# A hybrid decoder block on eight cores: another order of the weight units in the rounds, and rooms of the attention that join the load ring at other points

## The edit

1. In F0 and V the pattern becomes two round units, four others; in F1 and K two round units, eight others. In F0 the w1k and w1v units are among the others. The number of units and their work stay as they are. What was placed "at" a unit stays there; turns of the own blocks move to the next round unit by the same rule as before.
2. The rooms that the attention's queries and keys occupied join the ring at the units at which they are last read (mb3.0, mb3.4), and one is used once at I.5 after mb2.3. The passing slots are now eight, for pa0.0 to pa1.3, besides that at I.5.
3. pe, w2 and b2 are loaded by SP after unit 8, g_post and x_own by POOL after pa1.3. Two semaphores are shared. The tile o_by_token (OT) moves to the room of att_lo.

```diff
@@ -61,10 +61,10 @@
 ROUNDS = (
     ("C", ("qa0",), (0, 0, 1, 1, 1, 1, 2, 2)),
-    ("F0", ("qa1", "w1k", "w1v"), (2, 2, 2, 2, 2, 2, 2, 2)),
-    ("F1", ("sg0", "sg1", "ma0", "ma1"), (4, 4, 4, 4, 4, 4, 4, 4)),
-    ("K", ("qb0", "qb1", "ma2", "ma3"), (4, 4, 4, 4, 4, 4, 4, 4)),
-    ("V", ("mb0", "mb1"), (2, 2, 2, 2, 2, 2, 2, 2)),
+    ("F0", ("qa1", "w1k", "w1v"), (0, 4, 0, 4, 0, 4, 0, 4)),
+    ("F1", ("sg0", "sg1", "ma0", "ma1"), (0, 8, 0, 8, 0, 8, 0, 8)),
+    ("K", ("qb0", "qb1", "ma2", "ma3"), (0, 8, 0, 8, 0, 8, 0, 8)),
+    ("V", ("mb0", "mb1"), (0, 4, 0, 4, 0, 4, 0, 4)),
 )
@@ -162,42 +162,55 @@
 X_FREE = ("V", 7)
 HEADS_FREE, Y_FREE = ("X", 0), ("I", 15)
-FIRST_PASSING = ("pa2", 2)
+QUERIES_FREE, KEYS_FREE, LAST_KEYS_FREE = ("mb3", 4), ("mb2", 3), ("mb3", 0)
...
-SMALL_LOADS = 12
+SMALL_LOADS = [16] * 12 + [48, 4]
...
+RING_GROWS = (
+    (X_FREE, [48 + 4 * r for r in range(16)]),
+    (LAST_KEYS_FREE, [Z_AT + 44]),
+    (QUERIES_FREE, [Z_AT + 48, 121, Z_AT + 68]),
+    (HEADS_FREE, [Z_AT + 72]),
+    (Y_FREE, [0, 4, 8, 112]),
+)
+
+PASSING = (
+    (("I", 5), KEYS_FREE, [Z_AT + 28]),
+    (("pa0", 0), HEADS_FREE, [Z_AT + kb for kb in (36, 40, 52, 56, 60)]),
+    (("pa1", 1), QUERIES_FREE, [Z_AT + 4]),
+    (("pa1", 2), HEADS_FREE, [Z_AT + 28, Z_AT + 32]),
+)
...
-    for reader, places in ((X_FREE, [48 + 4 * r for r in range(16)]),
-                           (HEADS_FREE, [121] + [Z_AT + kb for kb in (44, 48, 68, 72)]),
-                           (Y_FREE, [0, 4, 8, 112])):
+    for reader, places in RING_GROWS:
...
-    passing = [len(slot_at) + n for n in range(6)]
-    slot_at += [Z_AT + kb for kb in (28, 32, 36, 40, 52, 56)]
+    for kb in sorted({kb for first, reader, places in PASSING for kb in places}):
+        freed_by[len(slot_at)] = next(AT[reader] for first, reader, places in PASSING if kb in places)
+        slot_at.append(kb)
+    for first, reader, places in PASSING:
+        pinned.update({AT[first] + n: slot_at.index(kb) for n, kb in enumerate(places)})
...
-        if 0 <= u - AT[FIRST_PASSING] < len(passing):
-            r = passing[u - AT[FIRST_PASSING]]
+        if u in pinned:
+            r = pinned[u]
...
-        OT = z("o_by_token", [P, T], F32, 60)
+        OT = z("o_by_token", [P, T], F32, 26)
...
@@ -487,6 +502,9 @@
                     sp.dma_start(con[:], consts).then_inc(con_in, 16)
                     sp.dma_start(wgf[:], w_gate).then_inc(wg_in, 16)
+                    sp.dma_start(pe2[:], pe).then_inc(cmp_in, 16)
+                    sp.dma_start(w2s[:], w2).then_inc(cmp_in, 16)
+                    sp.dma_start(b2s[:], b2).then_inc(cmp_in, 16)
...
         def _(pool):
-            pool.dma_start(pe2[:], pe).then_inc(cmp_in, 16)
-            pool.dma_start(w2s[:], w2).then_inc(cmp_in, 16)
-            pool.dma_start(b2s[:], b2).then_inc(cmp_in, 16)
...
-            wait_unit(pool, AT[FIRST_PASSING] + 1)
+            wait_unit(pool, AT["pa1", 3])
             pool.dma_start(GP[0:1], g_post).then_inc(gains_in, 16)
-            wait_unit(pool, AT[FIRST_PASSING] + 3)
             pool.dma_start(XR[:], x_own).then_inc(xr_in, 16)
```

More of the change, by code:

```diff
@@ L169 @@
     0, 128, 256, 384, 832, 864, 896, 904, 912, 944, 976, 980)
-SMALL_LOADS = 12
+SMALL_LOADS = [16] * 12 + [48, 4]
 FIRST_TWO, LAST_TWO = AT["pa0", 0], len(STREAM) - 3
+RING_GROWS = (
[11 more added lines that the diff above has]
+)
 def plan_slots():
     slot_at = [4 * (SPLIT_RING + r) for r in range(RAW_BASE)]
-    handed_back = {}
-    for reader, places in ((X_FREE, [48 + 4 * r for r in range(16)]),
-                           (HEADS_FREE, [121] + [Z_AT + kb for kb in (44, 48, 68, 72)]),
-                           (Y_FREE, [0, 4, 8, 112])):
+    handed_back, pinned, freed_by = {}, {}, {}
+    for reader, places in RING_GROWS:
         handed_back[AT[reader]] = list(range(len(slot_at), len(slot_at) + len(places)))
+        freed_by.update({r: AT[reader] for r in handed_back[AT[reader]]})
         slot_at += places
-    passing = [len(slot_at) + n for n in range(6)]
-    slot_at += [Z_AT + kb for kb in (28, 32, 36, 40, 52, 56)]
-    slot_of, before, use_of, lands = [], [], [], []
-    last, uses = {}, {RAW_BASE + n: 1 for n in range(SMALL_LOADS)}
+    for kb in sorted({kb for first, reader, places in PASSING for kb in places}):
[3 more added lines that the diff above has]
+        pinned.update({AT[first] + n: slot_at.index(kb) for n, kb in enumerate(places)})
+    slot_of, before, landed_at, lands = [], [], [], []
+    last, reached = {}, {RAW_BASE + n: count for n, count in enumerate(SMALL_LOADS)}
     ring = list(range(RAW_BASE))
-    freed_by = {r: reader for reader, slots in handed_back.items() for r in slots}
-    freed_by.update({r: AT[HEADS_FREE] for r in passing})
     for u in range(len(STREAM)):
@@ L208, in plan_slots @@
             lands.append(r - 1)
-            use_of.append(use_of[u - 1])
+            landed_at.append(landed_at[u - 1])
         else:
-            uses[r] = uses.get(r, 0) + 1
+            reached[r] = reached.get(r, 0) + 16
             lands.append(r)
-            use_of.append(uses[r])
+            landed_at.append(reached[r])
         last[r] = u
-    return slot_at, slot_of, before, use_of, lands, freed_by
-SLOT_AT, SLOT_OF, BEFORE, USE_OF, LANDS, FREED_BY = plan_slots()
+    return slot_at, slot_of, before, landed_at, lands, freed_by
+SLOT_AT, SLOT_OF, BEFORE, LANDED_AT, LANDS, FREED_BY = plan_slots()
 def with_next(u):
@@ L233, in at @@
             return nc.alloc_sbuf_tensor_at(name, shape, dt, offset=base + int(kb * KB))
-        slot_at, slot_of, before, use_of, lands, freed_by = SLOT_AT, SLOT_OF, BEFORE, USE_OF, LANDS, FREED_BY
+        slot_at, slot_of, before, landed_at, lands, freed_by = SLOT_AT, SLOT_OF, BEFORE, LANDED_AT, LANDS, FREED_BY
         raw, low, two = [], [], {}
@@ L379, in hybrid_block @@
         vec_in, con_in, cmp_in, kd_kcs_in = (sem(n) for n in ("vec_in", "con_in", "cmp_in", "kd_then_kcs_in"))
-        small_loads = [(s, 1) for s in x_in] + [(wg_in, 1), (mask_in_s, 1), (vec_in, 1), (con_in, 1)]
-        assert len(small_loads) == SMALL_LOADS
-        landed = [sem(f"unit_landed{r}") for r in range(RAW_BASE)] + [s for s, loads in small_loads]
+        rdiag_ready = sem("rdiag_ready")
+        small_loads = x_in + [wg_in, mask_in_s, vec_in, con_in, cmp_in, rdiag_ready]
+        assert len(small_loads) == len(SMALL_LOADS)
+        landed = [sem(f"unit_landed{r}") for r in range(RAW_BASE)] + small_loads
         landed += [sem(f"unit_landed{r}") for r in range(len(landed), len(slot_at))]
@@ L389, in hybrid_block @@
             "const_ok", "x_hi_ready", "x_lo_ready", "xo_ready", "sq_done", "ssum_ready", "sums_done", "std_ready", "rstd_ready"))
-        rdiag_ready, rrow_done, rrow_ready = sem("rdiag_ready"), sem("rrow_done"), sem("rrow_ready")
+        rrow_done, rrow_ready = sem("rrow_done"), sem("rrow_ready")
         lb_shifted, lb_exp = sem("lb_shifted"), sem("lb_exp")
@@ L683, in project @@
             def project(u, d):
-                pe_.wait_ge(landed[lands[u]], 16 * use_of[u])
+                pe_.wait_ge(landed[lands[u]], landed_at[u])
                 pe_.wait_ge(yf_ready, d + 1)
@@ L1064, in split_hi @@
                     act.wait_ge(unit_done, SPLIT_UNITS[n - SPLIT_RING] + 1)
-                act.wait_ge(landed[r], 16 * use_of[u])
+                act.wait_ge(landed[r], landed_at[u])
                 act_fn(whi[n % SPLIT_RING][:], raw[r], ACT.Copy).then_inc(hi_ready, 1)
```

## What the kernel has to compute

```python
h = x
mix = hybrid_mixer(rms_norm(h, pre_mix_g), w_in, ...)
h = h + rms_norm(mix, post_mix_g)
ff = (silu(n @ w_gate) * (n @ w_up)) @ w_down      # n = rms_norm(h, pre_ffn_g), inner width 5632
out = h + rms_norm(ff, post_ffn_g)
```

## Where the time went without the edit

| what | value |
|---|---|
| median of 3 runs | 961.88 us (960.85 to 963.88) |
| profiled execution | 972.53 us, span 970.7 us on core 1, the slowest |
| spans of the eight cores | 964.1 to 970.7 us |
| busy, share of the span | PE 88%, VectorE 26%, ScalarE 21%, POOL 3% |
| read by DMA | 275 MB a core, 284 GB/s over the span |
| loads | 250 of 512 KB and 127 of 1 MB from SP |

### One profiled run, no edit

How to read it: one execution, slowest core, us unless ns; L and a number is a source line. 1 busy time by engine, 2 the same in 40 slices (tenths; PEclk the granted TensorE clock), 3 DMA queues, 4 the chain that set the end, 5 groups by cost and what they waited for, 6 DMA issues and landing times.

```text
span 970.7 us, 11072 instructions; the slowest of 8 cores (964.1 to 970.7 us)
## 1 busy us (share of the span) xinstructions
PE 852.7 (88%) x4411; PEld 447.6 (46%) x4411; DVE 254.1 (26%) x434; ACT 204.2 (21%) x325; POOL 28.9 (3%) x29
## 2 busy tenths in 40 slices
PE   7999999999999999999998999997767777666765
PEld 6766785656666665566663343332222222211111
DVE  5656443322536534451123020000000000000001
ACT  3624342113132233454220121010000001000000
POOL 5400000000000000000000000000000000000000
PEclk8999999999999999899999899999999899999999
DMA  8948668989986557959999999999999999999994
GB/s 277 304 148 248 189 191 225 277 288 283 259 251 216 195 191 240 336 188 278 334 332 333 323 335 336 335 335 335 333 339 337 335 336 334 333 335 340 330 335 158
DMA packets 59282, 277.33 MB, mean 286 GB/s; under 512 B 6736, under 2 KB 6784, under 8 KB 42912
## 3 DMA queue, kind: packets, MB, share of 16 engines
q1 hardware_dynamic: 58512, 274.37, 87.4%
q0 software_dynamic: 720, 2.26, 0.9%
HBM read 275.03 MB, written 0.52 MB: 284 GB/s over the span
## 4 chain that ended last, share of the span: by engine, by line
PE 49%; DMA 32%; DVE 1%; ACT 1%; issue 1%; DVEq 0%; SPq 0%; ACTq 0%
PE ps L551 48%; DMA w_raw<-in_w 32%; PE ps L604 1%; DVEq L1416 0%; ACT w_hi L1066 0%; DVE y L1831 0%; DVE own_out L1785 0%; ACT own_out L1336 0%; ACT own_out L1103 0%; SPq L480 0%; DVE merge_gates_first L1787 0%; DVE w_lo L1421 0%; ACT junk L1212 0%; PE ps L783 0%; DVE h L1752 0%
## 5 line engine op out<-in xcount | busy, mean ns | idle before, releaser
L551 PE MATMUL ps<-w_raw,h_gained 128*64 128x512 f32 x704 | 174.5, 628 | 48.3 <-DMA w_raw<-in_w 48.1
L551 PE MATMUL ps<-w_raw,hidden 128*64 128x512 f32 x352 | 90.3, 624 | 42.9 <-DMA w_raw<-in_w 42.6
L551 PEld LDWEIGHTS ps<-w_raw,h_gained 128*64 128x64 f32 x704 | 46.4, 141 | 157.0 <-DMA w_raw<-in_w 81.1
L1421 DVE TENSOR_TENSOR w_lo<-w_raw,w_hi 128x1024 fp32r<-128x1024 f32 x56 | 71.7, 1282 | 157.5 <-ACT w_hi L1066 157.2
L551 PE MATMUL ps<-w_raw,own_x 128*64 128x512 f32 x448 | 108.7, 608 | 0.0
L551 PE MATMUL ps<-x_hi,w_hi 128*128 128x512 f32 x256 | 104.5, 414 | 4.6 <-ACT w_hi L1066 3.8
L551 PE MATMUL ps<-x_lo,w_hi 128*128 128x512 f32 x256 | 99.8, 395 | 0.0
L551 PE MATMUL ps<-x_hi,w_lo 128*128 128x512 f32 x256 | 98.8, 390 | 0.0
L1066 ACT ACTIVATE w_hi<-w_raw 128x1024 fp32r<-128x1024 f32 x56 | 59.3, 1058 | 161.5 <-DMA w_raw<-in_w 139.5
L551 PEld LDWEIGHTS ps<-w_raw,hidden 128*64 128x64 f32 x352 | 23.3, 140 | 106.8 <-DMA w_raw<-in_w 70.1
L551 PEld LDWEIGHTS ps<-x_hi,w_hi 128*128 128x128 f32 x256 | 49.0, 192 | 31.1 <-issue 15.1
(11 more groups left out here) (293 smaller groups left out, 863.6 us busy)
## 6 DMA issues: line engine op xcount, KB each, us to landing
w_raw<-in_w SPq DMA_DIRECT2D x127, 1024.0 KB, 27.8
w_raw<-in_w SPq DMA_DIRECT2D x250, 512.0 KB, 8.1
x_in<-in_x_t SPq DMA_DIRECT2D x8, 512.0 KB, 14.6
w_raw<-in_x_tok SPq DMA_DIRECT2D x8, 512.0 KB, 15.3
cmp_in_k<-cmp_in_k POOLq DMA_DIRECT2D x2, 256.0 KB, 5.9
cmp_in_v<-cmp_in_v POOLq DMA_DIRECT2D x2, 256.0 KB, 7.8
rope_k<-in_rope_k POOLq DMA_DIRECT2D x1, 512.0 KB, 6.6
x_own<-in_x_own POOLq DMA_DIRECT2D x1, 512.0 KB, 9.9
```

Source lines behind the costliest of these rows:

```text
L551: return nc.tensor.matmul(o, l, r, start=start, stop=stop, skip_group_check=True)
L1421: tt(low[r], raw[r], whi[p][:].bitcast(F32), SUB).then_inc(lo_ready, 1)
```

## A guess before measuring

Matrix engine was taken to bound the first half, weight bytes the second. Gains of 6.5 (ring) and 2.75 (5.3 - 3.4 + 1.55 - 0.7) sum to 9.25 us, from 961.88 to 952.6 us; range 945.5 to 959.5.

## Timing with the edit

New time over old: 0.9943, so faster.

The changed kernel takes 957.53 us (median of 8 runs, 957.22 to 958.25), the kernel before 962.56 beside it: ratio 0.9943, 95% interval 0.993 to 0.9956, so 5.0 us faster. The forecast was 952.6 with a range of 945.5 to 959.5. The side is right and the time lies in the range, but the gain is little more than half of the 9.25 us that I summed up, and under the 6 to 13 us to which I had given my 0.54. It lies in the 3 to 6 us of rival (a), which had 957.1 and a chance of 0.17.

What follows compares the result with a forecast made beforehand.

Steps and rivals of the forecast that it cites:

- rival (a): Ring's lead given back: queue dry at 242 and again at 256, gain 3 to 6 us, 957.1 us, chance 0.17.
- The frame: Whole kernel: matrix engine paces the first half, bytes the second; time is DMA's last idle moment plus remaining bytes at 336 GB/s.
- Part 1: Ring grows sooner, filling the 9.9 us DMA hole before X.0: 6.5 us gained, bounds 3.5 and 7.8.
- The five units: Loads asked for by the end of X.0: 189 instead of 184, worth 5 x 1.56 = 7.8 us of transfers.
- nothing is lost on that stretch as long as the queue never runs dry: Up to position 241: lead larger than before or equal, so no loss; the queue may run dry once, at 242.
- my two rates: Load pace up to position 241: 1.56 us a unit at 336 GB/s, or 1.69 at 311 GB/s up to 507 us.
- Part 2: Rounds F0 to V: 14 fewer runs of other units between round units, 0.38 us each, 5.3 us gained.
- Part 3: F1, K and V.0: eight round units wait up to 0.84 us each for their load, costing 3.4 of 0 to 6.7 us.
- Rival (b): Late round units in the rounds end slower: 965.3 us, or 979 with clock drops; needs average wait 1.6 us; chance 0.09.
- Smaller parts: Two waits vanish, 1.55 us gained, including 1.1 for cmp_out_v; adjacent score steps lose 0.7; moved loads and side work count nothing.
- Rival (d): Order makes no difference: the hole fills but eight cores at once get less each; 2.75 us at best, chance 0.08.

Runs made afterwards that it cites:

- e9_grow: Old order and the six passing slots of before, only the ring's rooms joining sooner, against the kernel before: 966.98 us, ratio 1.0011.
- e11_order2: New order alone, ring growth and passing slots of before, against the kernel before, on the third chip: 963.03 us, ratio 0.9969.
- e12_after2: The whole changed kernel measured again, against the kernel before, on the third chip: 961.05 us, ratio 0.9955.
- third group: Four kernels on one chip against the kernel before: rooms sooner alone 1.0011, passing sooner alone 0.9975, order alone 0.9969, whole change 0.9955.
- first measurement: The changed kernel against the kernel before, both profiled: 957.53 us beside 962.56, ratio 0.9943.
- first group: Four kernels on one chip against the kernel before: order alone 1.003, ring with old order 0.9968, change with six or eight later passing slots 1.0055, 1.0039.
- e1_order: New order alone, ring growth and passing slots of before, against the kernel before, on the first chip: 969.32 us, ratio 1.003.

## Review

### Why the prediction was right, and where its size failed

**The frame** was right. The second half runs at DMA shares of 1.00 and 338 GB/s, the chain ends in loads from 657.73 us on, and what moves the end is DMA's idle time before that, plus what the matrix engine gains ahead of it.

**Part 1, taken as 6.5 us with bounds of 3.5 and 7.8, is the step that failed.** All parts of the ring together, growth and passing, gave 3.1 and 2.8 us with the old order, less than my worst case. The five units did leave five places sooner, as computed, which is worth 7.8 us; but 5.1 us of idle time came back after X.0 (table above), where I had allowed for 1.3. What failed is the sentence "nothing is lost on that stretch as long as the queue never runs dry", after which I looked for a dry queue at 242 only. I had compared the lead with the lead before, and not the pace of the requests with the pace of the bytes. Where a load waits for a unit a fixed number of places back, requests come at the matrix engine's pace: in e9_grow every 1.87 us while DMA takes 1.56, and a head start of 8 us was down to 1.6 sixteen units later. In the changed kernel the passing slots from pa0.0 on put off that moment, and it comes later: on core 6 positions 209 to 235 are asked for from 461.74 to 504.75 us, 1.65 us a unit. In the mean of the eight cores 3.3 of the 5.1 us lie ahead of the issue of position 241, where I had put nothing, and 1.8 between it and the first loads behind it. The queue ran dry ahead of 242 on three of the eight cores only: DMA lost time while loads were still in flight. The moment at 242 itself came nearly as computed: on core 6 a queue dry for 1.2 us at the issue and DMA idle for about 3 us in 507 to 535, within the 1 to 6 us given. Between the landings of 190 and 241 a unit took (522.38 - 440.90) / 51 = 1.60 us there and 1.64 in the mean of the cores, between my two rates of 1.56 and 1.69.

**Part 2, 14 x 0.38 = 5.3 us.** The unit price was right, the count was not. Counted from the end of one unit to the end of the next, a run of eight in F1 and K takes 1.04 + 7 x 0.86 us, and the second round unit of a pair without other work takes 5.44 us where it took 5.63. But the second of a pair often has side work, and some of that runs in 64 columns. Before it stood behind the other units, in their mode. Timeline of the kernel before, core 1, ahead of V.1:

```profile
303.22 0.39 PE L551 MATMUL ps<-w_hi,x_lo 128*128 128x512 f32 x1
303.54 1.94 PE L551 MATMUL ps<-w_raw,own_x 128*64 128x512 f32 x8
305.31 1.07 PE L551 MATMUL ps<-q_decayed,k_decayed 128*64 128x32 f32 x16
306.31 1.12 PE L551 MATMUL ps<-keys,consts 128*128 128x512 f32 x2
```

and of the changed kernel, core 6:

```profile
302.93 0.39 PE L565 MATMUL ps<-w_hi,x_lo 128*128 128x512 f32 x1
303.25 1.12 PE L565 MATMUL ps<-q_decayed,k_decayed 128*64 128x32 f32 x16
304.30 1.13 PE L565 MATMUL ps<-keys,consts 128*128 128x512 f32 x2
```

The change of columns on both sides of the 16 small matmuls is still paid, with no other unit there to share it. V.1 and V.3 took 7.59 us instead of 7.38 (medians of eight cores), K.3 and K.5 6.74 instead of 6.55, K.7 6.71 instead of 6.53, where I had counted on 0.19 us less. These five places lose 0.37 to 0.40 us each, 1.9 us in all. The timelines of core 1 show the same at the other four: 16 small matmuls in 64 columns, now between matmuls in 128 (at K.3 from 239.79 to 240.86 us), and before with an own unit ahead of them. (The Trainium skill, TensorEngine Tiling (Array Packing), Key Properties: a change of tiling mode drains the engine. The trace agrees here too: the loss at these places is that of one such run, whether 16 matmuls of 1.12 us stand in it or eight units.) That is the second, smaller miss.

**Part 3, late round units, taken as 3.4 us of 0 to 6.7.** Right in kind (the waits are for VectorE's low part, four on core 1 and six on core 6, the load in the chain ahead of them) and too dear in the mean over the cores: 1.8 us, 2.2 in e11_order2, 1.6 in e12_after2, where the kernel before has 0.5 on its slowest core. It is unevenly spread: the slowest core of the profile has 5.0 us, above my middle, and single waits reach 2.3 us where I had bounded each by 0.84. The loads show why. The eight of each core took 3.0 to 7.8 us from issue to landing, all 64 together 4.5 in the mean. By the working of the prediction a load leaves no wait up to 7.03 - 2.37 - 0.07 = 4.6 us. The two loads from which I took my price landed after 4.5 and 5.4 us: one was as slow as the mean of the 64, the other slower than all but six. (The Trainium skill, DMA: Bandwidth & Descriptors, Anatomy of one DMA, gives its fit for a DMA on the gpsimd path; these loads are issued by SP, and the prediction carried it over without saying so. It makes 3.2 us of a unit, an estimate, and so no wait at all. A few of the 64 loads are as fast as that; the mean is not, and the measurement decides.) Rival (b) needed an average wait of 1.6 us on each of eight; the worst core here had 5.0 us in all.

That the sum of parts 2 and 3 came out well was luck: both were too large, and the errors cancel.

**Smaller parts.** The score step waits 0.7 us, as forecast; the wait for cmp_out_v, 1.1 us on core 1 and 1.4 in the mean, is gone. By rounds, means of eight cores, F0 went from 68.5 to 67.1 us, F1 from 79.1 to 77.4, K from 78.8 to 79.0 and V from 77.1 to 77.8. The sum is -2.2, and from C to X.0 -2.8, for a forecast of -2.75. The order alone gained 3.0 us in the third group.

So 9.25 became 5.0: parts 2 and 3 and the small ones stayed near 2.8, part 1 went from 6.5 to 2 or 3. **Rival (a)** named the outcome, a lead given back, and came to 957.1; but it saw the dry moments only at 242 and 256. Of what the changed kernel lost the larger part lies before them, and for the rooms alone all of it, at 440 to 480 us. Rival (d), eight cores getting less each, is not what happened: the rate from 640 us on was 338 GB/s against 336.

What stays open: why the first chip granted 0.81 so often to the new order and not to the old one. The same order ran on other chips without it. That dense pairs of round units brought it about is a reading of three kernels against one, and was not shown; the changed kernel itself was not in that group, and how it does on that chip is open. So are the halves of the order, and whether growth and passing add up. No kernel that ran was faster than the changed one.

### What to carry to other kernels

Filling a DMA hole by asking sooner is worth something only if the requests behind it also come sooner. Compare the pace of the requests with the pace of the bytes over the whole stretch up to the point where DMA is bound for good: where requests are tied to the matrix engine's pace and that is slower, a head start is eaten, and here only more slots in flight kept it. And look where DMA still has idle time before you take a slot's place in the stream for the place where it helps: here one slot used before the hole was worth something, and eight after it nothing until the rooms had opened a second hole.

When units are put in another order to save changes of tiling, list the small side matmuls with their columns too; a side job in the wrong place keeps the change that the order was meant to save. And an edit worth 0.3% should be measured on more than one chip.

### What the runs showed of the hardware

A third level of the granted clock, beside 1.00 and 0.50: 0.81, in stretches. Neither profile of the first measurement has any. On the chip of the first group they are 15.2 us long on cores 4 to 7 and 3.2 to 11.6 on cores 0 to 3, and cores 0 and 1, 2 and 3, 4 and 5, 6 and 7 have them in pairs, at the same moments within a microsecond. On the other two chips they come on fewer pairs of cores or none, mostly after 500 us and up to 164 us in one piece, in old and new order alike. Windows of e1_order, core 4, in one such stretch and right behind it:

```profile
198.00:213.00 15.00, 15.00 (x60) 0.82 0.88 281
213.00:223.00 10.00, 10.00 (x47) 0.99 0.84 263
```

The matrix engine was busy throughout, before, in and after the stretch; it was no wait that lowered this clock. Inside such stretches the units took 1.17 times as long (first group above), less than the 1.23 of the clocks' ratio. (The Trainium skill, TensorE: Matmul & The Clock Gate, Part 1: The HAM clock gate, Seeing it yourself, tells of a peak-current limiter that takes a whole die to 13/16 of the clock once three of its cores run dense matmuls. The level in the traces agrees with 13/16. That the whole die goes down together, they do not show: here it is pairs of cores, for a time, and in both profiles of the first measurement eight busy cores never went there.) Comparing the mean granted clock of each core comes ahead of comparing two kernels.
